# Reordering small operations behind the sparse attention: state weighing around a chunk, off-diagonal products last, keys' transposes a chunk later, memory values signalled by halves

## The chip, the cores and the metric

The kernel runs on the 8 cores of one Trainium2 chip. Each core computes 128 of the 1,024 output rows by itself, and there is no exchange between cores. The metric is the device time in microseconds (us) of the slowest core, as a median over executions. All values are float32. A product of two float32 matrices is made of three matrix products on operands that are split in a rounded high part and a rest (`H` and `L` in the names): high by high, high by rest and rest by high.

## The reference

One layer of a streaming encoder on x of shape (1024, 1024), with a memory of 256 rows. Cut to what matters here:

```python
u = _rms(x, norm_mix)
# one projection, split into three mixers and their gates
y_dsa = dsa_mixer(...)   @ w_br_dsa   # sparse attention, 16 heads
y_swa = swa_mixer(...)   @ w_br_swa   # sliding window attention
y_ssm = mamba2_mixer(...) @ w_br_ssm  # state space mixer, chunked scan
merged = g0 * y_dsa + g1 * y_swa + g2 * y_ssm
x = x + merged @ w_out
# cross attention to the memory
q = _rms((u @ wq).reshape(b, s, XA_HEADS, XA_HEAD_DIM), q_norm)
kv = (m @ wkv).reshape(b, m.shape[1], 2, XA_HEADS, XA_HEAD_DIM)
k, v = _rms(kv[:, :, 0], k_norm), kv[:, :, 1]
x = x + softmax(q k^T * scale) v @ wo
x = x + swiglu_ffn(_rms(x, norm_ffn), w_gate_up, w_down)

# inside the state space mixer
y_diag = einsum(cb * decay_in, x)              # within a chunk
y_off = einsum(cm, prev) * exp(a_cum)          # off-diagonal: state of earlier chunks
y = (y_diag + y_off + xs * d_skip) * silu(z)
```

## The kernel before

**Weights as a stream.** All weight matrices lie in one stream of chunks of 128 x 1024 float32 values (512 KB). SyncE's queue loads each chunk into one of 7 buffers `wraw`, or, for the feed-forward part, into one of 20 (`wffn` and `wraw`); it starts a load when the rest of the chunk that used the buffer before has been made. ScalarE (ACT) rounds the chunk into one of 5 buffers `wH` (line 1186), VectorE (DVE) makes the rest `wL` (line 1615), and TensorE (PE) multiplies with both (line 647 in `gemm`, lines 901 to 903 in `memory`). `w_used` counts the chunks that PE has finished; a rounding waits for the chunk five places back, whose buffer it takes.

**Order.** Each engine has its own instruction list, and the order in each is written out by hand. `round_past(name, less)` on ACT and `rest_past(name, less)` on DVE work off all roundings and rests up to four chunks behind the named matrix, less the given number. `done(engine, name)` waits until PE has finished the named matrix. `free[bank]` counts how often a PSUM bank was read out, and `use_bank` makes PE wait for that.

**Where the change lies.** After the sparse attention PE multiplies with `swa1`, `dsa0`, `dsa1`, then `mem0` (keys of the memory, first half), `ssm0`, `ssm1`, `mem1`, `out0`, `out1`, `mem2` (values of the memory, first half), `xq0`, `xq1` (the queries of the cross attention), `mem3` (second half of the values) and `xo0`, `xo1`; then comes the feed-forward part. Each has four chunks. A chunk of `gemm` is 6 matmuls of 128x512, a chunk of `memory` 12: for each of the two halves of the memory's rows (m = 0, then m = 1) six, into a PSUM bank of its own. Three pieces of small work stand between them:

- State space mixer. `weigh(n)` (DVE, line 1962, n = 0 to 3) multiplies decays with the chunk's products into `tmp`. PE's small matmuls `within(n)` (line 1009) need it, and they are woven into `dsa1`, one after each of its first 16 large matmuls. DVE also scales the off-diagonal products into `q_tok` (line 1979), and adds them to the skip term in `y_tok` (line 1988).
- Keys. `turn_keys` (PE, line 672) transposes the scaled keys `xk`, which DVE scales at line 2048, in 16 transposes between chunks of `mem2`. DVE then copies them to `xkT` (line 2056).
- Memory values and cross attention. ACT copies the two banks of `mem2` to `xv` (line 1545), after which PE may use the banks for `xq0` and `xq1`. In `mem3` PE weaves in the queries' transposes (`turn_queries`) ahead of chunk 2 and the scores (`cross_scores`, line 1090) ahead of chunk 3; the scores need the queries with their gain in `tmp` (DVE, line 2071). DVE copies the two banks of `mem3` to `xv` (line 2081), ACT copies the transposed probabilities to `pT` (line 1564), and PE multiplies `pT` with `xv` (line 1123).

Of the kernel before, what the change touches and what calls it, by code (L numbers as in the profile page):

```python
# [168 lines left out]
def build(nc, ap, out):  # L169
# [8 lines left out]
    with ctx:  # L178
        def sem(name):
            return ctx.enter_context(nc.semaphore(name))  # L180
# [102 lines left out]
        ck_t, ck_cp, kv_pe, kv_rs, kv_out = (sem(x) for x in ("ck_t", "ck_cp", "kv_pe", "kv_rs", "kv_out"))  # L283
        ik, dt_s = sem("ik"), sem("dt_s")
        ix_pe, ix_relu, ix_acc = sem("ix_pe"), sem("ix_relu"), sem("ix_acc")
        tk_set, tk_sum, tk_mag, tk_val, masked, swm_s = (sem(x) for x in ("tk_set", "tk_sum", "tk_mag", "tk_val", "masked", "swm_s"))
        cv_first, cv_tap, cv_out, x_t, x_w, x_own, bt_cp, xs, xs_cp, bc_out = (
            sem(x) for x in ("cv_first", "cv_tap", "cv_out", "x_t", "x_w", "x_own", "bt_cp", "xs", "xs_cp", "bc_out"))
# [36 lines left out]
        def sm_(c, n=1):  # L325
            return small[:, c:c + n]
# [18 lines left out]
        def done(eng, name):  # L345

            eng.wait_ge(w_used, used_by(name))
# [290 lines left out]
        def _(pe):  # L638
# [250 lines left out]
            def memory(i, dst, between):  # L889

                c0, count, n, kn = tiles[f"mem{i}"]
                for c in range(c0, c0 + count):
                    if c - c0 in between:
                        between[c - c0]()
                    lo_ready(pe, c)
                    for m, q in itertools.product(range(MT), range(kn)):
                        if c == c0 and q == 0 and i >= 2:
                            use_bank(pe, f"mem{i}{'ab'[m]}")
                        k = (c - c0) * kn + q
                        w, wl = wH[:, slot(c), q * n:(q + 1) * n], wL[:, slot(c), q * n:(q + 1) * n]  # L900
                        mm(dst[m], mH[:, m, k, :], w, start=(k == 0), stop=False)
                        mm(dst[m], mH[:, m, k, :], wl, start=False, stop=False)
                        last = mm(dst[m], mL[:, m, k, :], w, start=False, stop=(k == KT - 1))
                    last.then_inc(w_used, 1)


# [199 lines left out]
            def memory_values(i, between):  # L1106
                memory(i, (bank_of(f"mem{i}a"), bank_of(f"mem{i}b")), between)

            memory_values(2, {1: turn_tokens, 2: turn_keys})
            gemm("xq0", **from_set(5))  # L1110
            gemm("xq1", **from_set(5))
            memory_values(3, {2: turn_queries, 3: cross_scores})
# [61 lines left out]
        def _(act):  # L1174
# [365 lines left out]
            round_past("mem2", 3)  # L1540
            rounded_set(5)
            round_past("mem2")
            done(act, "mem2")
            for m in range(MT):
                act.activation(xv[:, m, 0:512], bank_of(f"mem2{'ab'[m]}"), ACT.Copy, scale=sm_(MRS + m)).then_inc(free[m], 1)  # L1545

            for i in range(2):
# [56 lines left out]
        def _(dve):  # L1604
# [370 lines left out]
            rest_past("dsa0", 3)  # L1975

            dve.wait_ge(d_st, 1)
            for g in range(GROUPS):
                dve.tensor_tensor(by(q_tok[:, g * 512:(g + 1) * 512], 8), by(ps[:, OFF_BANK[g], :], 8), wide(own[:, 1, 8 * g:8 * g + 8], [P, 8, HD]),
                                  ALU.mult).then_inc(d_off, 1)  # L1980
            rest_past("dsa0", 2)
            for n in range(4):
                weigh(n)

            dve.wait_ge(d_off, GROUPS)
            dve.wait_ge(d_skip, 1)
# [79 lines left out]
                rest_past("xq1", 2 - 2 * half)  # L2066
            dve.wait_ge(c_q, 6)
            dve.tensor_tensor(by(q_tok[:, :], XH), by(q_tok[:, :], XH), wide(sm_(CSS, XH), [P, XH, XD]), ALU.mult).then_inc(c_q, 1)
            rest_past("mem3", 1)
            dve.wait_ge(c_q, 8)  # L2070
            dve.tensor_tensor(tmp[:, 0, :].rearrange("p (h i t) -> p h i t", h=XH, i=2),
                              banks(6).rearrange("p (h i t) -> p h i t", h=XH, i=2),
# [3 lines left out]
            dve.tensor_reduce(sm_(CMX, XH), by(banks(4), XH), AXX, ALU.max).then_inc(c_mx, 1)  # L2076
            dve.wait_ge(c_mx, 1)
            dve.tensor_scalar(sm_(CNEG, XH), sm_(CMX, XH), -XA_SCALE, None, ALU.mult).then_inc(c_mx, 1)
            done(dve, "mem3")
            for m in range(MT):  # L2080
                dve.tensor_scalar(xv[:, m, 512:1024], bank_of(f"mem3{'ab'[m]}"), sm_(MRS + m), None, ALU.mult).then_inc(free[m], 1)
            dve.wait_ge(c_e, XH)
            dve.reciprocal(sm_(CREC, XH), sm_(CSUM, XH)).then_inc(c_fin, 1)
# [104 lines left out]
```

## Time and profile before

| | |
|---|---|
| time, median of 3 runs | 638.39 us (637.16 to 639.01) |
| time of the profiled execution | 637.87 us |
| span of its slowest core (core 6) | 636.0 us |
| spans of the eight cores | 628.2 to 636.0 us (core 5: 633.0) |
| PE matmul busy | 600.1 us, 94% |
| DVE busy | 457.7 us, 72% |
| ACT busy | 414.3 us, 65% |
| moved by DMA | 112.29 MB, mean 177 GB/s |

The span runs from a core's first to its last instruction; the time around it, here 1.9 us, is start and end. Matmuls are pipelined: a row of one gives a duration of about 0.4 us, while the next starts about 0.23 us after it, so distances are read from start to start. The places of the change lie between 405 and 520 us of the span.

### The profile page before, as it was taken

Reading aid. Unit: us, or ns where it says so; the run is one execution under the profiler, and the core shown is the slowest. Engines: PE = TensorE matmul, PEld = TensorE weight load, DVE = VectorE, ACT = ScalarE, POOL = GpSimd, SP = SyncE. Lnnn points to the kernel's source line nnn. Section 1 sums busy time; section 2 is a strip of 40 time slices with the busy share of each in tenths; the row PEclk is TensorE's granted clock in tenths of the full one; section 3 lists DMA queues with packets and bytes.
Section 4 is the critical chain, followed back from the end, with each engine's and each line's share of the span. In section 5 each row is a group of like instructions: output and inputs, shape, how many; then the busy total and the mean of one; then the engine's idle time right before and its main releaser. Section 6 shows DMA issues by size and latency. Waiting matters only on the chain.

```text
span 636.0 us, 8420 instructions; the slowest of 8 cores (628.2 to 636.0 us)
## 1 busy us (share of the span) xinstructions
PE 600.1 (94%) x3167; PEld 507.3 (80%) x3167; DVE 457.7 (72%) x531; ACT 414.3 (65%) x589; POOL 65.3 (10%) x168
## 2 busy tenths in 40 slices
PE   7989999999999999769989999999999989999996
PEld 6989987888888888559788888787867777788885
DVE  3785788543545597797757664799798848899994
ACT  5775565877756257848666554668565536988882
POOL 3111351232211001000021001000000000000000
PEclk9989999999999999998979999999999999999999
DMA  8844663211011039975222330467999846999970
GB/s 237 286 133 111 199 198 92 75 60 40 33 34 44 27 107 267 323 239 167 92 94 100 100 131 3 145 215 250 316 280 338 298 178 220 322 340 319 326 289 33
DMA packets 31704, 112.29 MB, mean 177 GB/s; under 512 B 3760, under 2 KB 4144, under 8 KB 31664
## 3 DMA queue, kind: packets, MB, share of 16 engines
q1 hardware_dynamic: 31664, 111.76, 54.8%
q8 instruction: 25, 0.41, 0.3%
q14 instruction: 15, 0.12, 0.1%
HBM read 111.22 MB, written 0.52 MB: 176 GB/s over the span
## 4 chain that ended last, share of the span: by engine, by line
PE 72%; DVE 15%; DMA 5%; ACT 4%; issue 3%; SPq 0%; DVEq 0%; ACTq 0%
PE ps L647 22%; DVE wL L1615 7%; PE ps L672 6%; PE ps L826 6%; PE ps L827 6%; PE ps L828 6%; PE ps L987 4%; DMA wraw<-in_wstream 3%; PE ps L692 2%; PE ps L694 2%; PE ps L693 2%; PE ps L1157 2%; PE ps L1159 2%; PE ps L1158 2%; PE ps L850 1%
## 5 line engine op out<-in xcount | busy, mean ns | idle before, releaser
L1615 DVE TENSOR_TENSOR wL<-wraw,wH 128x1024 fp32r<-128x1024 f32 x145 | 177.5, 1255 | 16.2 <-ACT wH L1186 13.7
L1186 ACT ACTIVATE wH<-wraw 128x1024 fp32r<-128x1024 f32 x151 | 155.6, 1053 | 30.3 <-PE ps L647 13.4
L1781 DVE SCALAR_TENSOR_TENSOR acc<-ps,pcol,acc 128x1023 f32<-128x1023 f32 (+5 forms) x36 | 41.3, 1148 | 59.4 <-ACT acc L1288 58.6
L826 PE MATMUL ps<-uH,wH 128*128 128x512 f32 x160 | 64.2, 401 | 0.6 <-DVE sc L1730 0.6
L828 PE MATMUL ps<-uH,wL 128*128 128x512 f32 x160 | 63.3, 395 | 0.0
L827 PE MATMUL ps<-uL,wH 128*128 128x512 f32 x160 | 63.2, 395 | 0.0
L647 PE MATMUL ps<-wH,a0H 128*128 128x512 f32 x128 | 53.0, 414 | 8.6 <-DVE wL L1615 8.0
L647 PE MATMUL ps<-wH,a1H 128*128 128x512 f32 (+1 forms) x144 | 56.7, 394 | 2.2 <-ACT xv L1545 0.8
L1615 DVE TENSOR_TENSOR wL<-wffn,wH 128x1024 fp32r<-128x1024 f32 x45 | 52.8, 1221 | 5.5 <-ACT wH L1186 4.1
L647 PE MATMUL ps<-wH,a1L 128*128 128x512 f32 (+1 forms) x144 | 55.3, 384 | 0.0
L647 PE MATMUL ps<-wL,a1H 128*128 128x512 f32 (+1 forms) x144 | 55.3, 384 | 0.0
L647 PE MATMUL ps<-wH,a0L 128*128 128x512 f32 x128 | 52.2, 408 | 0.0
L647 PE MATMUL ps<-wL,a0H 128*128 128x512 f32 x128 | 52.0, 406 | 0.0
L1186 ACT ACTIVATE wH<-wffn 128x1024 fp32r<-128x1024 f32 x45 | 46.5, 1058 | 8.1 <-PE ps L647 4.8
L987 PEld LDWEIGHTS ps<-kvt,pT 128*128 128x128 f32 x256 | 38.6, 197 | 10.3 <-ACT pT L1450 6.6
L1329 ACT ACTIVATE counted<-sc,small 128x1024 f32<-128x1024 f32 x31 | 38.3, 1235 | 5.8 <-POOL small L572 5.6
L987 PE MATMUL ps<-kvt,pT 128*128 128x64 f32 x256 | 36.9, 270 | 3.9 <-ACT pT L1450 2.5
L647 PEld LDWEIGHTS ps<-wH,a0H 128*128 128x128 f32 x128 | 24.4, 191 | 15.8 <-DVE wL L1615 8.3
L826 PEld LDWEIGHTS ps<-uH,wH 128*128 128x128 f32 x160 | 30.1, 188 | 7.9 <-DVE sc L1730 1.0
L828 PEld LDWEIGHTS ps<-uH,wL 128*128 128x128 f32 x160 | 30.1, 188 | 7.2
L827 PEld LDWEIGHTS ps<-uL,wH 128*128 128x128 f32 x160 | 30.1, 188 | 6.9
L1443 ACT ACTIVATE tmp<-tmp,small 128x1024 f32<-128x1024 f32 x16 | 19.9, 1241 | 23.0 <-DVE small L1915 23.0
(323 smaller groups left out, 1264.0 us busy)
## 6 DMA issues: line engine op xcount, KB each, us to landing
wraw<-in_wstream SPq DMA_DIRECT2D x151, 512.0 KB, 6.2
wffn<-in_wstream SPq DMA_DIRECT2D x45, 512.0 KB, 13.6
xin<-in_x_win SPq DMA_DIRECT2D x4, 512.0 KB, 8.8
wraw<-in_wstream SPq DMA_DIRECT2D x4, 344.0 KB, 9.6
kvt<-in_x_win SPq DMA_DIRECT2D x2, 512.0 KB, 8.7
sc<-in_x_win SPq DMA_DIRECT2D x2, 512.0 KB, 8.5
xv<-in_mem SPq DMA_DIRECT2D x2, 512.0 KB, 9.7
sc<-in_bar SPq DMA_DIRECT2D x1, 512.0 KB, 7.3
```

Of the source, the lines that this page charges most:

```text
L647: done = mm(*args, **kwargs)
L672: last = turn(dst[:, k * P:(k + 1) * P], src[:, k * P:(k + 1) * P], ident[:, :])
L692: mm(dst, uH[:, b, k, :], cH[:, k, :], start=(k == 0), stop=False)
L826: mm(dst, w, uH[:, b0:b1, k, :], start=(k == 0), stop=False)
L827: mm(dst, w, uL[:, b0:b1, k, :], start=False, stop=False)
L828: last = mm(dst, wl, uH[:, b0:b1, k, :], start=False, stop=(k == KT - 1))
L987: ins = mm(ps[:, bank_no(f"dv{half}"), o:o + HD], pT[:, u % 2, b * P:(b + 1) * P], kvt[:, b, HD:2 * HD], start=(b == 0), stop=(b == NB - 1))
L1186: act.activation(hi, src, ACT.Copy).then_inc(w_hi, 1)
L1329: act.activation(counted[:, :], sc[:, :], ACT.Sign, scale=sm_(TNEG), bias=sm_(TMAG), accum_out=sm_(TSUM))\
L1443: act.activation(tmp[:, u % 2, :], tmp[:, u % 2, :], ACT.Exp, bias=sm_(DNEG + u), scale=sm_(N_Q + u), accum_out=sm_(DSUM + u))\
L1615: dve.tensor_tensor(lo, src, hi.bitcast(F32), ALU.subtract).then_inc(w_lo_d, 1)
L1781: dve.scalar_tensor_tensor(out=acc[:, t % 2, a + back:S], in0=conv_out(t)[:, 0:S - a - back], scalar=col(CW + tap * XC + j), in1=acc[:, t ...
```

## The change

Four edits, all of them in the order of work or in what a wait waits for; no operation is added or taken out, but for two signals that matmuls send.

1. DVE, state space mixer: two of the four `weigh` come first, ahead of the rest of one weight chunk, the other two behind it, and the scaling of the off-diagonal products comes last. Before, the scaling came first, then the rest, then all four `weigh`.
2. PE: `turn_keys` stands ahead of the fourth chunk of `mem2` in place of the third.
3. DVE: two rests of weight chunks stand ahead of the queries' gain (into `tmp`) in place of three.
4. PE signals `mv_first` with the last matmul of m = 0 in `mem2` and `mem3`; the copy of the first bank waits for that, and the second for the end of the matrix. Before, both waited for the end.

```diff
+                        if i >= 2 and m == 0 and k == KT - 1:
+                            last.then_inc(mv_first, 1)
                     last.then_inc(w_used, 1)
...
-            memory_values(2, {1: turn_tokens, 2: turn_keys})
+            memory_values(2, {1: turn_tokens, 3: turn_keys})
...
-            done(act, "mem2")
             for m in range(MT):
+                if m:
+                    done(act, "mem2")
+                else:
+                    act.wait_ge(mv_first, 1)
                 act.activation(xv[:, m, 0:512], bank_of(f"mem2{'ab'[m]}"), ACT.Copy, scale=sm_(MRS + m)).then_inc(free[m], 1)
...
             dve.wait_ge(d_st, 1)
+            weigh(0)
+            weigh(1)
+            rest_past("dsa0", 2)
+            weigh(2)
+            weigh(3)
             for g in range(GROUPS):
                 dve.tensor_tensor(by(q_tok[:, g * 512:(g + 1) * 512], 8), by(ps[:, OFF_BANK[g], :], 8), wide(own[:, 1, 8 * g:8 * g + 8], [P, 8, HD]),
                                   ALU.mult).then_inc(d_off, 1)
-            rest_past("dsa0", 2)
-            for n in range(4):
-                weigh(n)
...
-            rest_past("mem3", 1)
+            rest_past("mem3", 2)
...
-            done(dve, "mem3")
             for m in range(MT):
+                if m:
+                    done(dve, "mem3")
+                else:
+                    dve.wait_ge(mv_first, 2)
                 dve.tensor_scalar(xv[:, m, 512:1024], bank_of(f"mem3{'ab'[m]}"), sm_(MRS + m), None, ALU.mult).then_inc(free[m], 1)
```

What this does to the order is shown at three places. Line numbers in the changed kernel are up to 11 higher. First VectorE behind the last decays of the state space mixer, where `q_tok<-ps,own` is the scaling of the off-diagonal products and `tmp<-pT,ps` is `weigh`. Before:

```order
L1615 TENSOR_TENSOR wL<-wraw,wH 128x1024 [waits w_hi] x2
L1979 TENSOR_TENSOR q_tok<-ps,own 128x512 [waits d_st]
L1979 TENSOR_TENSOR q_tok<-ps,own 128x512
L1615 TENSOR_TENSOR wL<-wraw,wH 128x1024 [waits w_hi]
L1962 TENSOR_TENSOR tmp<-pT,ps 128x512 [waits d_x,d_g,d_e]
L1962 TENSOR_TENSOR tmp<-pT,ps 128x512 [waits d_e] x3
L1988 TENSOR_TENSOR y_tok<-xk,q_tok 128x1024 [waits st_tr,d_skip,d_off]
```

And the same stretch of VectorE in the changed kernel:

```order
L1621 TENSOR_TENSOR wL<-wraw,wH 128x1024 [waits w_hi] x2
L1968 TENSOR_TENSOR tmp<-pT,ps 128x512 [waits d_g,d_x,d_e,d_st]
L1968 TENSOR_TENSOR tmp<-pT,ps 128x512 [waits d_e]
L1621 TENSOR_TENSOR wL<-wraw,wH 128x1024 [waits w_hi]
L1968 TENSOR_TENSOR tmp<-pT,ps 128x512 [waits d_e] x2
L1990 TENSOR_TENSOR q_tok<-ps,own 128x512 x2
L1996 TENSOR_TENSOR y_tok<-xk,q_tok 128x1024 [waits st_tr,d_skip,d_off]
```

The first `weigh` moved up by three operations; the addition into `y_tok` now stands directly behind the scaling whose result it waits for (`d_off`).

Second TensorE at the end of the second chunk of `mem2` (`mH` and `mL` are the memory). Before, the keys' transposes (`ident,xk`) follow it:

```order
L903 MATMUL ps<-wH,mL 128x512
L672 MATMUL ps<-ident,xk 128x128 [waits k_step]
L672 MATMUL ps<-ident,xk 128x128 x15
L901 MATMUL ps<-wH,mH 128x512 [waits w_lo_d]
L902 MATMUL ps<-wL,mH 128x512
```

In the changed kernel, on TensorE at the end of the third chunk of `mem2`:

```order
L903 MATMUL ps<-wL,mH 128x512
L904 MATMUL ps<-wH,mL 128x512
L673 MATMUL ps<-ident,xk 128x128 [waits k_step]
L673 MATMUL ps<-ident,xk 128x128 x15
L902 MATMUL ps<-wH,mH 128x512 [waits w_lo_d]
```

The transposes moved behind 12 large matmuls, which is one chunk.

Third VectorE in the cross attention, from the scaled queries on (`tmp<-ps,pcol` is the queries' gain, `xv<-ps,small` the copies of the memory values). Before:

```order
L2068 TENSOR_TENSOR q_tok<-q_tok,small 128x1024 [waits c_q]
L1615 TENSOR_TENSOR wL<-wraw,wH 128x1024 [waits w_hi] x3
L2071 TENSOR_TENSOR tmp<-ps,pcol 128x1024 [waits c_q]
L1615 TENSOR_TENSOR wL<-wraw,wH 128x1024 [waits w_hi]
L2076 TENSOR_REDUCE small<-ps 128x4 [waits c_s]
L2078 TENSOR_SCALAR small<-small 128x4 [waits c_mx]
L2081 TENSOR_SCALAR xv<-ps,small 128x512 [waits w_used]
L2081 TENSOR_SCALAR xv<-ps,small 128x512
```

And in the changed kernel, on VectorE:

```order
L2076 TENSOR_TENSOR q_tok<-q_tok,small 128x1024 [waits c_q]
L1621 TENSOR_TENSOR wL<-wraw,wH 128x1024 [waits w_hi] x2
L2079 TENSOR_TENSOR tmp<-ps,pcol 128x1024 [waits c_q]
L1621 TENSOR_TENSOR wL<-wraw,wH 128x1024 [waits w_hi] x2
L2084 TENSOR_REDUCE small<-ps 128x4 [waits c_s]
L2086 TENSOR_SCALAR small<-small 128x4 [waits c_mx]
L2092 TENSOR_SCALAR xv<-ps,small 128x512 [waits mv_first]
L2092 TENSOR_SCALAR xv<-ps,small 128x512 [waits w_used]
```

One rest moved behind the queries' gain, and the two copies now wait for different signals. ACT's two copies of `mem2` changed in the same way.

## Rows read from the trace of the kernel before

**Rows 1.** The page's chain that ended last, by engine, share of the span.

```profile
PE 72%; DVE 15%; DMA 5%; ACT 4%; issue 3%; SPq 0%; DVEq 0%; ACTq 0%
```

**Rows 2.** Chain in order of time, core 6: start us, us, what.

```profile
435.80 11.24 PE ps L647 x48
```

**Rows 3.** Timeline of PE, 411 to 420 us: start, us, instruction, [idle before, releaser].

```profile
411.59 0.39 PE L647 MATMUL ps<-wH,a0H 128*128 128x512 f32 x1
413.82 0.43 PE L1009 MATMUL ps<-bar,tmp 128*128 128x64 f32 x2 [1.84 <-DVE tmp L1962]
...
419.15 0.50 PE L647 MATMUL ps<-wH,a0H 128*128 128x512 f32 x1
```

**Rows 4.** Timeline of DVE, 410 to 420 us.

```profile
410.76 1.28 DVE L1979 TENSOR_TENSOR q_tok<-ps,own 128x512 f32<-128x512 f32 x2
...
413.09 2.48 DVE L1962 TENSOR_TENSOR tmp<-pT,ps 128x512 f32<-128x512 f32 x4
415.48 1.22 DVE L1988 TENSOR_TENSOR y_tok<-xk,q_tok 128x1024 f32<-128x1024 f32 x1
...
417.87 1.22 DVE L1615 TENSOR_TENSOR wL<-wraw,wH 128x1024 fp32r<-128x1024 f32 x1
419.01 0.68 DVE L1902 TENSOR_TENSOR scr<-ps,gates 128x512 f32<-128x512 f32 x1
419.84 0.69 DVE L1905 TENSOR_TENSOR s_tok<-s_tok,scr 128x512 f32<-128x512 f32 x1
```

**Rows 5.** Timeline of PE, 478 to 488 us, third and fourth chunk of mem2.

```profile
478.30 0.40 PE L903 MATMUL ps<-wH,mL 128*128 128x512 f32 x1
479.43 1.97 PE L672 MATMUL ps<-ident,xk 128*128 128x128 f32 x16 [0.73 <-DVE xk L2048]
...
486.56 0.40 PE L903 MATMUL ps<-wH,mL 128*128 128x512 f32 x1
487.73 0.50 PE L647 MATMUL ps<-wH,a1H 128*128 128x512 f32 x1 [0.78 <-ACT xv L1545]
```

**Rows 6.** Timeline of ACT, the copies of mem2.

```profile
486.99 1.26 ACT L1545 ACTIVATE xv<-ps,small 128x512 f32<-128x512 f32 x2 [1.65 <-PE ps L903]
```

**Rows 7.** Timeline of PE, 508 to 518 us: scores, last chunk of mem3, values.

```profile
508.10 0.40 PE L903 MATMUL ps<-wH,mL 128*128 128x512 f32 x1
509.18 3.72 PE L1090 MATMUL ps<-xkT,tmp 128*128 128x256 f32 x16 [0.68 <-DVE tmp L2071]
...
515.30 0.41 PE L903 MATMUL ps<-wH,mL 128*128 128x512 f32 x1
...
516.38 0.66 PE L672 MATMUL ps<-ident,tmp 128*128 128x128 f32 x4 [0.24 <-ACT tmp L1560]
517.41 3.69 PE L1123 MATMUL ps<-xv,pT 128*128 128x256 f32 x16 [0.37 <-DVE xv L2081]
```

**Rows 8.** Timelines of DVE and, last row, ACT, 504 to 517 us.

```profile
504.50 3.49 DVE L1615 TENSOR_TENSOR wL<-wraw,wH 128x1024 fp32r<-128x1024 f32 x3
507.90 1.22 DVE L2071 TENSOR_TENSOR tmp<-ps,pcol 128x1024 f32<-128x1024 f32 x1
...
515.75 1.41 DVE L2081 TENSOR_SCALAR xv<-ps,small 128x512 f32<-128x512 f32 x2 [1.38 <-PE ps L903]
...
516.21 0.61 ACT L1564 ACTIVATE pT<-ps 128x512 f32<-128x512 f32 x1
```

**Rows 9.** SP's weight load issued at 490.5 us on core 6.

```profile
DMA to landing us min/median/max: 5.9/5.9/5.9
```

**Rows 10.** Timeline of ACT on core 5, last rounding ahead of xq1's copy.

```profile
495.04 1.06 ACT L1186 ACTIVATE wH<-wraw 128x1024 fp32r<-128x1024 f32 x1 [0.19 <-DMA wraw<-in_wstream]
```

**Rows 11.** SP's last two weight loads, issued at 598.7 and 600.2 us.

```profile
DMA to landing us min/median/max: 17.6/17.7/17.8
```

**Rows 12.** Timeline of ACT, the last rounding of a weight chunk.

```profile
623.90 1.06 ACT L1186 ACTIVATE wH<-wffn 128x1024 fp32r<-128x1024 f32 x1 [0.31 <-PE ps L1159]
```

**Rows 13.** Busy time by stretch, core 6: PE, PEld, DVE, ACT, POOL, then granted clock.

```profile
320.00:330.00 10.00, 10.00 (x48) 9.03 (x48) 4.04 (x8) 5.73 (x9) 0.22 (x1) 0.66 0.26 77
```

More of the change, by code:

```diff
@@ L285, in build @@
         ix_pe, ix_relu, ix_acc = sem("ix_pe"), sem("ix_relu"), sem("ix_acc")
+        mv_first = sem("mv_first")
         tk_set, tk_sum, tk_mag, tk_val, masked, swm_s = (sem(x) for x in ("tk_set", "tk_sum", "tk_mag", "tk_val", "masked", "swm_s"))
```

## Prediction

> **What bounds the kernel now.** I read the page's chain first: 72% of it is PE and 15% DVE [rows 1]. So a microsecond counts only where PE waits, or where DVE's own list is what PE waits for next. Then I asked the list of waits which idle gaps PE has behind the sparse attention, and read each in the timelines, with what the releasing engine did before. Four of them are the places of this change: 2 us ahead of the small products in `dsa1` [rows 3], two of about 0.9 us ahead of the keys' transposes and ahead of `xq0` [rows 5], and one of 0.9 us ahead of the scores [rows 7]; a fifth, of half a microsecond, stands ahead of the values' product there. Distances are from start to start. Back to back, 48 large matmuls take 11.24 us, 0.23 us each [rows 2]; what a distance has above that is a wait.
>
> **Edit 1, the weighing (DVE around 411 us).** PE starts the first large matmul of `dsa1` at 411.59 and the first small product at 413.82 [rows 3], 2.0 us later than its pace. It waits for `weigh(0)`, which starts at 413.09; ahead of it stand the scaling, 1.28 us from 410.76, and one rest [rows 4]. With the new order `weigh(0)` starts at 410.76 and is done at about 411.45, so this wait goes as a whole. But what is late next? After 12 large matmuls PE needs the rest of `dsa1`'s third chunk. That one is made from 417.87 to 419.09 and PE starts the chunk at 419.15 [rows 3, 4]: already now it starts as soon as it can. Ahead of that rest DVE has the same operations as before in another order, and it never idles between 410.76 and 417.87. Hence PE comes to the chunk at 417.15 and waits 2.0 us there. The stall moves by six microseconds; its price stays. One thing is added: the sum into `y_tok` starts at 415.48 [rows 4] behind `weigh(3)`, from which it needs nothing; now it stands behind the scaling whose result it reads. The pair at 419.01 and 419.84 shows what that costs: the second reads the first's result and starts 0.15 us after its end, while the rest from 417.87 ends at 419.09, 0.08 us after the next start [rows 4]. So each dependence costs 0.22 us of DVE's time. DVE has next to no idle time from here to the set of operands for `ssm0`, for which PE waits at 435.80 [rows 2], so I carry this through: **+0.2 us**. Bounds: -0.1 (had PE some slack) and +0.3.
>
> **Edit 2, the keys' transposes.** PE's last matmul of the chunk ahead starts at 478.30, the transposes at 479.43, waiting for DVE's scaled keys [rows 5]: 1.13 against 0.23, a wait of 0.90 us. Put a chunk later, 12 matmuls or 2.8 us run in the meantime, and the keys are long there. The rests of that chunk exist by then, since DVE makes those of all of `mem2` ahead of the keys. Nothing is behind the transposes that is in a hurry: the copy into `xkT` is needed only by the scores, 25 us later. **-0.90 us.**
>
> **Edit 4 at mem2.** PE's last matmul starts at 486.56 and `xq0` at 487.73 [rows 5]: 1.17 against 0.23, 0.94 us of wait. ACT starts the two copies at 486.99, together 1.26 us [rows 6], so one takes some 0.66, and a copy starts 0.43 after the start of the matmul that releases it. With the early signal the first copy hangs on the matmul six places before the end (1.4 us earlier): 485.17 + 0.43 + 0.66 is 486.26 and with the 0.1 to 0.25 us of a signal still ahead of 486.79, when `xq0` could start. `xq0` needs only that bank, `xq1` comes 5.6 us later. The wait goes: **-0.94 us**. ACT must be free: the one rounding ahead waits for the third chunk of `mem2`, which by edit 2 ends earlier, not later.
> The signal itself rides on a matmul. The last matmul of each chunk already sends one: the 48 matmuls of [rows 2] hold eight such signals and keep their 0.234 us each. I count nothing. The Trainium skill (TensorE: Matmul & The Clock Gate, The cost: per-tile semaphore tail) gives 26.3 ns for each increment sent; by it the two new ones would add 0.05 us to the sum, which is below what any run here can tell.
>
> **Edit 3, the queries' gain.** The scores start at 509.18, 1.08 us after the last matmul ahead: 0.85 us of wait for `tmp` [rows 7]. DVE makes it from 507.90, behind three rests of 3.49 us [rows 8]. One rest fewer brings it 1.1 us forward, more than the wait: **-0.85 us**. The rest that moved back, one of `xo0`, comes in DVE's idle time while PE does the scores (3.72 us, [rows 7]).
>
> **Edit 4 at mem3.** The values' product starts at 517.41, waiting for DVE's two copies, from 515.75 for 1.41 us [rows 7, 8]. With the early signal one copy lies beside the last six matmuls and the other is done at about 516.45. The next bound is near: ACT's copy of the probabilities ends at 516.82 [rows 8], and with 0.2 us of signal the product starts at 517.0. PE's own transposes, from 516.38, are no later. **-0.4 us**; bounds 0.3 and 0.6.
>
> **The sum.** +0.2 - 0.90 - 0.94 - 0.85 - 0.4 = -2.9 us. Each term is a wait of PE with PE's own work on both sides, so they add. Behind the cross attention PE runs the feed-forward part at the pace above; it begins 2.9 us earlier, and so do its loads, whose start hangs on `mem3` and on the rests. The profiled execution took 637.87 us (span 636.0 and 1.9 around it), which gives 635.0; the median of the runs shown is 638.39, 0.5 above the profiled one, so I say **635.5 us**. A measurement of this kernel tells 0.3%, or 1.9 us, from no change: 638.39 - 1.9 is 636.5.
>
> **Rivals.**
> *The transfers take edits 2 and 4 at `mem2` back (1.8 us).* Weight loads are dense around here. If PE asks for weights 1.8 us earlier, they need not be there. On core 6, the slowest, the last chunk that must be rounded ahead of `xq1`'s copy was issued at 490.5 and landed 5.9 us later, at 496.4 [rows 9]; it would be rounded at 495.9, so it may be late by half a microsecond at most, and its issue moves forward with DVE's work. On core 5 the same rounding waits for its transfer already, at 495.04 [rows 10], and the copy of `xq1` is queued on ACT behind it. There the 1.8 us are not to be had, but core 5's span is 3 us shorter. Where the slowest core behaves so, -1.1 remains: 637.4.
> *The early signals do nothing*, because ACT or DVE come to the copies late: -0.9 -0.85 +0.2 = -1.5, or 636.9. Against it: both engines idle ahead of the copies, ACT 1.65 us [rows 6].
> *The stream is the bound of the feed-forward part*, so all is given back: 638.4. For it: the load is issued at 600.2 and takes 17.8 us, so it lands at 618.0 [rows 11]; a queue this long means full transfers. Against it: ACT rounds this chunk at 623.90, and waits for PE, not for the transfer [rows 12]. The reserve of 5.9 us is twice what is asked. The Trainium skill (Perfetto Trace Analysis, Engine Utilization) gives 358 GB/s per core as the share of memory bandwidth; at that rate 512 KB take 1.46 us, more than the 1.40 us in which PE uses up a chunk of six matmuls, so by the page such a part would in the long run follow the transfers.
> *Slower: the clock.* Between 320 and 330 us the granted clock is 0.66 of 2.4 GHz on average [rows 13], a spell at the lower level, 1.2 GHz; it costs 0.34 of 10 us, 3.4 us. One such spell more, brought on by a wait that now lies elsewhere, outweighs the 2.9 us and gives 638.9; it decides from 2.9 us on. Against it: around the 2 us wait of now there is none, and the change leaves one wait of that length and removes three small ones.
>
> **How the numbers follow.** Forecast 0.66, transfers 0.14, no effect of the signals 0.10, stream 0.05, clock 0.05. Forecast and half of what lies at 636.9 make faster by over 0.3% 0.70; the transfers, the stream and the rest make 0.25 within 0.3%; 0.05 slower, though its 638.9 is hardly over the line. Range: upward to the transfers' case, 637.4; downward the bounds of edits 1 and 4 and of the waits' first matmuls (0.34 to 0.5 us long in place of 0.23) give 0.7 us more, and the measurement some tenths: 634.2.
>
> **What would show it.** In the profile after: PE's first small product of `dsa1` without a wait, and a wait of 2 us at `dsa1`'s third chunk for a rest (line 1621), at the same microsecond as before; `y_tok` starting 0.15 us behind the end of the scaling; no wait ahead of the keys' transposes, `xq0` and the scores; 0.4 us between the last transposes and the values' product less than now. From 405 to 435 us the changed kernel should be 0.2 us behind, from 520 on 2.9 ahead. The prediction is wrong if edit 1 gains (PE's pace, not the rests, sets `dsa1`), or if roundings on ACT wait for transfers between 488 and 500 us on the slowest core.

## The result, and the profile after

The changed kernel took 635.46 us (median of 9 runs, the profiled execution 635.56), the kernel before 637.19 us in the 9 runs beside it. Its time over that of the kernel before is **0.9966, with a 95% interval of 0.9952 to 0.9980**: 0.34% or 2.2 us faster, between 1.3 and 3.1 us. (The ratio goes by means; the two medians lie 1.7 us apart.) One of the nine runs took 658.98 us, with a lowered clock on one half of the chip; the ratio leaves it out, and where an experiment below has no ratio, too few runs were free of this, and only its profile is read.

The slowest core of the profiled execution is core 0, with a span of 633.7 us. First the page's chain by engine, to be held against [rows 1]: still PE with DVE behind it.

```profile
PE 73%; DVE 14%; ACT 5%; DMA 5%; issue 2%; POOL 0%; SPq 0%; DVEq 0%; ACTq 0%
```

**Edit 1.** The timeline of PE on core 0 (start, us, instruction, [idle before, releaser]) answers to [rows 3], and that of DVE to [rows 4]:

```profile
414.96 0.48 PE L648 MATMUL ps<-wL,a0H 128*128 128x512 f32 x1
...
415.41 0.48 PE L648 MATMUL ps<-wH,a0L 128*128 128x512 f32 x1
415.73 0.33 PE L1012 MATMUL ps<-bar,tmp 128*128 128x64 f32 x2
418.20 0.51 PE L648 MATMUL ps<-wH,a0H 128*128 128x512 f32 x1 [2.14 <-DVE wL L1621]
...
419.63 0.77 PE L648 MATMUL ps<-wH,a0L 128*128 128x512 f32 x1
420.21 0.52 PE L1012 MATMUL ps<-bar,tmp 128*128 128x64 f32 x2
420.49 0.77 PE L648 MATMUL ps<-wH,a0H 128*128 128x512 f32 x1
```

```profile
409.68 1.28 DVE L1968 TENSOR_TENSOR tmp<-pT,ps 128x512 f32<-128x512 f32 x2
410.87 1.22 DVE L1621 TENSOR_TENSOR wL<-wraw,wH 128x1024 fp32r<-128x1024 f32 x1
412.01 1.28 DVE L1968 TENSOR_TENSOR tmp<-pT,ps 128x512 f32<-128x512 f32 x2
413.20 1.28 DVE L1990 TENSOR_TENSOR q_tok<-ps,own 128x512 f32<-128x512 f32 x2
414.52 1.22 DVE L1996 TENSOR_TENSOR y_tok<-xk,q_tok 128x1024 f32<-128x1024 f32 x1
415.67 1.22 DVE L2000 TENSOR_TENSOR s_tok<-s_tok,gates 128x1024 f32<-128x1024 f32 x1
416.92 1.23 DVE L1621 TENSOR_TENSOR wL<-wraw,wH 128x1024 fp32r<-128x1024 f32 x1
```

The small products now run without a wait, and PE idles 2.14 us ahead of `dsa1`'s third chunk, until DVE has made its rest: the stall moved and did not shrink. Second, look at the last three rows of PE. Large matmuls there follow each other in 0.86 us with the small ones between them; ahead of the wait, on the same core, it was 0.45 us (414.96 to 415.41). The clock is at its lower level. The busy times by stretch (PE, PEld, DVE, ACT, POOL, then granted clock) of cores 0, 3 and 6 of the changed kernel say so:

```profile
405.00:425.00 20.00, 17.86 (x88) 15.21 (x88) 18.14 (x22) 15.40 (x16) 0.00 (x0) 0.91 0.50 168
...
405.00:425.00 20.00, 17.88 (x82) 15.09 (x81) 19.55 (x22) 13.58 (x18) 0.00 (x0) 0.83 0.67 192
...
405.00:425.00 20.00, 17.85 (x94) 14.83 (x93) 19.64 (x22) 13.63 (x17) 0.00 (x0) 1.00 0.65 192
```

A clock of 0.91 on average over 20 us is a spell of some 3.4 us at 1.2 in place of 2.4 GHz (0.09 x 20 x 2 would be 3.6, but 0.91 is rounded), 0.83 is one of 6.8 us, and 1.00 is none.

**Edits 2 and 4 at `mem2`.** PE on core 0, for [rows 5]:

```profile
481.00 0.40 PE L904 MATMUL ps<-wH,mL 128*128 128x512 f32 x1
481.23 1.91 PE L673 MATMUL ps<-ident,xk 128*128 128x128 f32 x16
...
484.17 0.40 PE L904 MATMUL ps<-wH,mL 128*128 128x512 f32 x1
484.40 0.40 PE L902 MATMUL ps<-wH,mH 128*128 128x512 f32 x1
...
485.56 0.40 PE L904 MATMUL ps<-wH,mL 128*128 128x512 f32 x1
485.80 0.40 PE L648 MATMUL ps<-wH,a1H 128*128 128x512 f32 x1
...
498.81 0.50 PE L902 MATMUL ps<-wH,mH 128*128 128x512 f32 x1 [0.46 <-ACTq L1560]
```

Both waits are gone: 0.23 us from the last large matmul to the keys' transposes, 0.24 to `xq0`. The matmul at 484.17 is the last of m = 0, which sends the new signal. The last row is a new one, and ACT's timeline on the same core shows what is behind it (the first two rows answer to [rows 6], the others to [rows 10]):

```profile
484.60 0.69 ACT L1551 ACTIVATE xv<-ps,small 128x512 f32<-128x512 f32 x1 [0.64 <-PE ps L904]
486.00 0.69 ACT L1551 ACTIVATE xv<-ps,small 128x512 f32<-128x512 f32 x1 [0.70 <-PE ps L904]
...
497.08 1.06 ACT L1189 ACTIVATE wH<-wraw 128x1024 fp32r<-128x1024 f32 x1 [0.92 <-DMA wraw<-in_wstream]
498.04 0.67 ACT L1558 ACTIVATE q_tok<-ps,small 128x512 f32<-128x512 f32 x1
```

The first copy of `mem2` starts 1.4 us ahead of the second. But the copy of `xq1` at 498.04 stands in ACT's list behind a rounding that waits 0.92 us for its transfer, and PE's second half of `mem3`'s first chunk needs the bank that this copy frees. The five weight loads issued between 484.5 and 491.3 us on this core took:

```profile
DMA to landing us min/median/max: 8.0/8.3/9.5
```

The one load of [rows 9], on core 6 of before, took 5.9 us. In the same stretch before, from 484 to 492 us, loads took 6.1 to 6.6 us on core 0 and 7.7 to 8.7 on core 5, whose rounding waited even then [rows 10].

**Edits 3 and 4 at `mem3`.** PE and DVE on core 0, for [rows 7, 8]:

```profile
507.36 3.62 PE L1093 MATMUL ps<-xkT,tmp 128*128 128x256 f32 x16
...
515.04 3.69 PE L1126 MATMUL ps<-xv,pT 128*128 128x256 f32 x16
```

```profile
505.75 1.22 DVE L2079 TENSOR_TENSOR tmp<-ps,pcol 128x1024 f32<-128x1024 f32 x1
...
512.39 0.75 DVE L2092 TENSOR_SCALAR xv<-ps,small 128x512 f32<-128x512 f32 x1
513.78 0.75 DVE L2092 TENSOR_SCALAR xv<-ps,small 128x512 f32<-128x512 f32 x1 [0.64 <-PE ps L904]
```

Neither the scores nor the values' product wait. And ACT's last rounding of a weight chunk waits for PE as before [rows 12], so the stream has not become the bound:

```profile
621.59 1.06 ACT L1189 ACTIVATE wH<-wffn 128x1024 fp32r<-128x1024 f32 x1 [0.32 <-PE ps L1162]
```

**All eight cores.** One row of one core can't tell a moved wait from a lost one. So I took from PE's timelines, on each core, the distances between seven marks, from start to start: the transposes of the sparse attention's output (on which `swa1`, `dsa0` and `dsa1` follow), `ssm0`, the transposes of the rows ahead of `mem2` and `xq0`, the queries' transposes, the values' product and `xo0`. Mean of the cores, and in brackets the lowest and the highest:

```
us from start to start            before                 changed
output's transposes to ssm0       36.34 (35.92-36.60)    36.54 (36.04-38.30)   edit 1
rows' transposes to xq0           12.91 (12.85-12.98)    11.21 (10.94-12.47)   edits 2, 4
xq0 to queries' transposes        16.92 (16.89-17.07)    17.02 (16.79-17.82)
queries' transposes to values     12.76 (12.73-12.78)    11.40 (11.37-11.43)   edits 3, 4
xo0 to the end                   112.99 (112.94-113.05) 113.00 (112.93-113.04)
output's transposes to the end   236.60 (236.13-237.08) 233.88 (233.00-236.75)
```

The mean core gained 2.7 us; the five cores without a spell of low clock gained 3.0 (233.00 to 233.22 against 236.13 to 236.17 on the three such cores of before). The three others took 233.79 (core 5), 234.91 (core 0) and 236.75 us (core 3).

### The profile page after: what moved, and what is told of

Its sections match the earlier page's. It is cut to its first block, busy times and chain, and to the rows that moved or that the text cites. A ratio compares the mean times of both kernels' runs of the same rounds, so it can differ in the third digit from the quotient of the medians.

```text
span 633.7 us, 8421 instructions; the slowest of 8 cores (625.9 to 633.7 us)
## 1 busy us (share of the span) xinstructions
PE 601.5 (95%) x3167; PEld 509.0 (80%) x3167; DVE 457.7 (72%) x531; ACT 414.5 (65%) x589; POOL 65.5 (10%) x168
## 4 chain that ended last, share of the span: by engine, by line
PE 73%; DVE 14%; ACT 5%; DMA 5%; issue 2%; POOL 0%; SPq 0%; DVEq 0%; ACTq 0%
PE ps L648 22%; DVE wL L1621 6%; PE ps L673 6%; PE ps L827 6%; PE ps L829 6%; PE ps L828 6%; PE ps L990 4%; DMA wraw<-in_wstream 3%; PE ps L1160 2%; PE ps L1161 2%; PE ps L1162 2%; PE ps L693 2%; PE ps L695 2%; PE ps L694 2%; PE ps L851 1%
## 5 line engine op out<-in xcount | busy, mean ns | idle before, releaser
L648 PE MATMUL ps<-wL,a0H 128*128 128x512 f32 x128 | 53.4, 417 | 0.0
L1332 ACT ACTIVATE counted<-sc,small 128x1024 f32<-128x1024 f32 x31 | 38.3, 1235 | 5.9 <-POOL small L573 5.6
```

Source lines behind the costliest of these rows:

```text
L648: done = mm(*args, **kwargs)
L1332: act.activation(counted[:, :], sc[:, :], ACT.Sign, scale=sm_(TNEG), bias=sm_(TMAG), accum_out=sm_(TSUM))\
```

## The experiments

All kernels are compared by this table's distances. Where a ratio is given, it is to the kernel before on the same chip. Theory A is the prediction's: the four edits act on PE's waits apart from each other, and edit 1 only moves one. What the trace after adds (B): the moved wait makes the clock spells dearer, and loads that come late take part of edit 4 back.

**e1, edit 1 alone.** To the kernel before:

```diff
+            weigh(0)
+            weigh(1)
+            rest_past("dsa0", 2)
+            weigh(2)
+            weigh(3)
             for g in range(GROUPS):
                 dve.tensor_tensor(by(q_tok[:, g * 512:(g + 1) * 512], 8), ...
-            rest_past("dsa0", 2)
-            for n in range(4):
-                weigh(n)
```

> The kernel before with edit 1 alone (weighing first, off-diagonal scaling last). Theory A (VectorE's list paces this stretch, the stall only moves): PE waits 2 us at the third chunk of dsa1 instead of at the first small product; from the transposes of the sparse attention's output to ssm0 the undisturbed cores take 36.06 us against 35.93 before, and the time is 0.1 to 0.2 us above before, ratio 1.000 (0.998 to 1.002). Rival B (the edit takes a real wait away): that stretch becomes 2 us shorter and the time falls by 2 us, ratio 0.997. Rival C (the longer wait, 2.1 us in place of 1.8, more often brings a spell of half clock on the slowest core): ratio 1.002 to 1.003.

Measured: ratio 1.001 (0.9996 to 1.0024). To `ssm0` 36.90 us in the mean, against 36.34: 36.05 to 36.06 on the three cores without a spell (+0.13), 36.8 to 36.9 on three with 3.4 us of low clock, 38.2 and 38.3 on two with 6.8 us. All other distances are those of before. On core 4, PE's wait and the busy times by stretch:

```profile
412.61 0.79 PE L647 MATMUL ps<-wH,a0H 128*128 128x512 f32 x1 [2.13 <-DVE wL L1615]
```

```profile
405.00:425.00 20.00, 17.87 (x82) 15.13 (x81) 19.13 (x23) 13.57 (x19) 0.00 (x0) 0.83 0.73 215
```

So edit 1 gains nothing, and costs 0.13 us on cores without a spell and 0.6 us in the mean of all (0.5 to the end).

**e2, edits 2, 3 and 4 without edit 1.** The changed kernel with the first edit taken back (the diff above, the other way).

> The changed kernel without edit 1: edits 2, 3 and 4. Theory A: all of the gain is here. On undisturbed cores from the residual's transposes in mem2 to xq0 11.0 us (12.9 before), from the queries' transposes to the scores 3.74 (4.54), from there to the values' product 7.68 (8.23), in all 3.2 us; on the slowest core a little comes back where weight loads are late, so the time is 2.2 to 3.2 us below before, ratio 0.9955 (0.995 to 0.9965). Rival B (edit 1 carries part of the gain): ratio nearer to 1 than the changed kernel's 0.9966, about 0.998.

Measured: ratio 0.9952 (0.9930 to 0.9974). To `ssm0` 36.34 us, as before to the hundredth; the end 233.40 us behind the first mark, 3.2 less than before and 0.5 less than the changed kernel. With e1's +0.5 the parts add up: -3.2 + 0.5 is -2.7. The ratio lies 0.0014 below that of the changed kernel, which the two intervals can't tell apart; the 0.5 us is read from the two profiles, and rests on how many cores had a spell in each.

**e3, edits 2 and 3 alone.** To the kernel before:

```diff
-            memory_values(2, {1: turn_tokens, 2: turn_keys})
+            memory_values(2, {1: turn_tokens, 3: turn_keys})
...
-            rest_past("mem3", 1)
+            rest_past("mem3", 2)
```

> Before with edits 2 and 3 only, no early signals. Theory A: the waits add singly. Residual's transposes to xq0 11.95 us (12.9 before, 11.0 changed), queries' transposes to scores 3.74, scores to values' product still 8.23; 1.7 us below before, ratio 0.9973. Rival: without the early signal the wait ahead of the keys' transposes comes back as a longer wait for the copies, then the first stretch stays near 12.9 and the ratio near 0.999.

Measured, from the profile (no ratio): rows' transposes to `xq0` 11.94 us (11.87 to 12.01), queries' transposes to the values 11.82 (11.79 to 11.84). PE on core 0 still has the two waits that edit 4 is to take:

```profile
482.34 0.51 PE L647 MATMUL ps<-wH,a1H 128*128 128x512 f32 x1 [0.78 <-ACT xv L1545]
...
511.05 3.69 PE L1123 MATMUL ps<-xv,pT 128*128 128x256 f32 x16 [0.33 <-DVE xv L2081]
```

Edit 2 is worth 12.91 - 11.94 = 0.97 us, edit 3 12.76 - 11.82 = 0.94; of e2's distances edit 4 then has 11.94 - 10.98 = 0.96 at `mem2` and 11.82 - 11.41 = 0.41 at `mem3`. What e3 adds besides: on three cores `xq0` to the queries' transposes takes 17.9 to 19.3 us in place of 16.9. Loads come late there without edit 4 too, and so the first mark to the end is only 1.4 us less than before in the mean, not the 1.7 expected. The fastest single execution took 635.22 us, the profiled one 638.96.

**e4, two rests earlier.** If B is right, the 2 us wait at `dsa1`'s third chunk must be broken up, not moved. To the changed kernel, on DVE (and on ACT the roundings that these rests need, ahead of two copies):

```diff
             weigh(2)
             weigh(3)
+            rest_past("dsa0", 1)
+            rest_past("dsa0")
             for g in range(GROUPS):
...
+            round_past("dsa0")
             read_out(act, "gate0", "gate5")
```

> The changed kernel with the roundings and rests of dsa1's third and fourth chunk moved up, ahead of the off-diagonal scaling on VectorE and ahead of swa1's copy on ScalarE; the same operations in another order. Theory A (VectorE's list up to the operands of ssm0 is the bound): PE waits neither at the small products nor at dsa1's third chunk, comes about 2 us earlier to the end of dsa1, and then waits 2 to 2.5 us at ssm0; from the attention's output to ssm0 still 36.0 to 36.2 us on undisturbed cores, ratio to the changed kernel 1.000. Rival B (what PE waits for is only the order of the rests): that stretch falls to 34 us. Rival C (the 2 us wait at dsa1 triggers the half-clock spells near 418 us): with the wait gone from there the spells vanish or move to ssm0, and the slowest core gains 0.5 to 1 us.

Measured: ratio 0.9958 (0.9923 to 0.9993). To `ssm0` 36.06 us on all eight cores (36.04 to 36.07), and the granted clock from 405 to 425 us is 1.00 on all of them. PE's waits on core 4, and its clock:

```profile
407.70 0.47 PE L648 MATMUL ps<-wH,a0H 128*128 128x512 f32 x1 [1.06 <-issue]
417.96 0.47 PE L902 MATMUL ps<-wH,mH 128*128 128x512 f32 x1 [0.90 <-DVE wL L1622]
430.81 0.47 PE L648 MATMUL ps<-wH,a1H 128*128 128x512 f32 x1 [0.63 <-DVE a1L L1900]
```

```profile
405.00:425.00 20.00, 18.04 (x95) 14.80 (x94) 19.57 (x22) 13.47 (x18) 0.00 (x0) 1.00 0.73 205
```

DVE's work is the same, and `ssm0` comes when it came in the changed kernel without a spell (36.05); three waits of 1.06, 0.90 and 0.63 us stand where one of 2.12 and one of 0.45 us (ahead of `ssm0`) were on core 4 of the changed kernel. The wait for `ssm0` of 2 to 2.5 us that was expected is spread over all three. For the first the profile names no releaser; ACT's copy that frees `swa1`'s bank for `dsa1`, held up by the two added roundings, ends at 407.60, 0.1 us ahead of it. Only what the clock took is gained, 0.5 us in the mean, too little for the ratio to show. It is not the whole: `xq0` to the queries' transposes took 16.79 to 18.70 us on these cores, 17.44 in the mean.

**e5, copies ahead of roundings.** For the other loss. On ACT, to the changed kernel: the copies that free PE's banks stand ahead of the roundings that may wait for a transfer.

```diff
-            round_past("mem2")
+            round_past("mem2", 1)
             for m in range(MT):
                 if m:
+                    round_past("mem2")
                     done(act, "mem2")
...
-                round_past(f"xq{i}")
+                round_past(f"xq{i}", 2 * i)
                 done(act, f"xq{i}")
...
+            round_past("xq1")
             act.wait_ge(c_q, 4)
```

> The changed kernel with three roundings of weight chunks moved on ScalarE from ahead of a copy to behind it: the last of mem2's set goes behind the first copy of mem2, and the last two of xq1's set behind the copy of xq1. Theory T (a late weight load costs time only because the copy PE waits for is queued behind the rounding that waits for the load): from xq0 to the queries' transposes all cores take 16.8 to 17.0 us where the changed kernel had up to 17.8 and the variants 18.3, and no core has more than 11.1 us from the residual's transposes to xq0; ratio to before 0.9945 to 0.996, 0.3 to 1 us below the changed kernel. Rival (the loads themselves are short and PE waits for weights in any order): the same cores are late by the same amounts, now with PE waiting for a rest of mem3 in place of the copy.

Measured, from the profile (no ratio): `xq0` to the queries' transposes 16.86 to 16.89 us on seven of eight cores, 17.65 on one, where the changed kernel had 16.79 to 17.82 (and 16.89 to 18.09 on this chip, in e8); rows' transposes to `xq0` 10.93 to 11.07 on all. ACT on core 0 waits for the transfer as before, but the copy of `xq1` waits for PE alone:

```profile
490.51 1.06 ACT L1189 ACTIVATE wH<-wraw 128x1024 fp32r<-128x1024 f32 x1 [0.80 <-DMA wraw<-in_wstream]
491.80 1.06 ACT L1189 ACTIVATE wH<-wraw 128x1024 fp32r<-128x1024 f32 x1 [0.23 <-DMA wraw<-in_wstream]
494.51 0.69 ACT L1559 ACTIVATE q_tok<-ps,small 128x512 f32<-128x512 f32 x1 [1.65 <-PE ps L648]
```

Late transfers cost PE little once no copy that PE needs is queued behind them. The one core at 17.65 (core 7) shows what is left, the rival of the expectation: PE waits 0.62 us at `mem3`'s first chunk, for a rest. The fastest single execution took 635.00 us, that of the kernel before on this chip 637.35. The clock spells at `dsa1` are untouched: six of eight cores have one.

**e6, one product on GpSimd.** To take work from DVE in place of moving it: the product of the sliding window's gate (`merged` in the code, `s_tok` in the rows, 1.22 us at 415.67 on DVE above) goes to the idle GpSimd.

```diff
+            def gated_sliding():
+                pool.wait_ge(g_sig, 2)
+                read_out(pool, "swa0", "swa1")
+                pool.tensor_tensor(merged[:, :], merged[:, :], gates[:, D:2 * D], ALU.mult).then_inc(g_swa, 1)
...
+            rest_past("dsa0", 1)
             dve.wait_ge(g_sig, 2)
             read_out(dve, "swa0", "swa1")
-            dve.tensor_tensor(merged[:, :], merged[:, :], gates[:, D:2 * D], ALU.mult).then_inc(g_swa, 1)
             dve.wait_ge(g_swa, 1)
-            rest_past("dsa0", 1)
```

The rest of `dsa1`'s third chunk moves ahead of DVE's wait for GpSimd, so this wait can't hold it up.

> The changed kernel with one multiplication of 128x1024, the sliding attention's gate (1.15 us of VectorE's list between the skip sum and the third rest of dsa1), given to GpSimd, which idles there; its own operations of this shape take 1.9 us. Theory A (VectorE's list paces the stretch): from the attention's output to ssm0 34.9 to 35.0 us on undisturbed cores (36.05 in the changed kernel), and PE waits 1 us at dsa1's third chunk in place of 2.1; 1.1 us faster than the changed kernel, ratio to before 0.995. Rival (another wait, for the gate or for the operands through ScalarE, takes its place): the stretch stays at 36 us. The half-clock spells near 418 us should become rarer if the 2 us wait brings them on.

Measured, from the profile (no ratio): to `ssm0` 36.62 us on the one core without a spell, 0.56 more than the changed kernel without a spell, where 1.1 less was expected, and 38.16 in the mean. GpSimd, DVE and PE on core 3:

```profile
405.34 2.38 POOL L631 TENSOR_TENSOR s_tok<-s_tok,gates 128x1024 f32<-128x1024 f32 x1 [27.37 <-ACT gates L1509]
...
405.77 3.03 DVE L2002 TENSOR_TENSOR y_tok<-xk,q_tok 128x1024 f32<-128x1024 f32 x1
408.72 1.21 DVE L1627 TENSOR_TENSOR wL<-wraw,wH 128x1024 fp32r<-128x1024 f32 x1
...
409.98 0.51 PE L654 MATMUL ps<-wH,a0H 128*128 128x512 f32 x1 [2.68 <-DVE wL L1627]
```

DVE's addition took 3.03 us in place of 1.22, on all eight cores. It ends at 408.80, 1.08 us behind GpSimd's end at 407.72: so it seems not to have run at a lower speed, but to have stood until GpSimd was nearly done. GpSimd's own product took 2.38 us, not the 1.9 expected. The 1.8 us that this costs are more than the 1.2 us taken off DVE. PE waits 2.68 us in place of 2.14, and seven cores have a spell, five of them 6.8 us long.

**e7, e4, e5 and e6 together.** In this order of DVE's list, GpSimd's product meets two scalings that read PSUM, and only the end of it an addition.

> The changed kernel with the three rearrangements together: rests of dsa1 early, copies ahead of roundings, the gate on GpSimd. If they act singly: stretch to ssm0 34.9 us on all cores, no half-clock spell between 400 and 430 us, xq0 to the queries' transposes at most 17.0 us; about 1.5 to 2.5 us faster than the changed kernel on the slowest core, ratio to before 0.993. If the faster PE only meets late loads earlier, the gain of the first stretch comes back as longer waits for loads between 440 and 500 us, and the ratio stays at 0.996.

Measured, from the profile (no ratio): to `ssm0` 35.65 to 35.69 us, `xq0` to the queries' transposes 16.87 to 16.89, the end 232.51 to 232.94, on all eight cores: 3.9 us less than before in the mean. GpSimd and DVE on core 0:

```profile
410.69 2.76 POOL L631 TENSOR_TENSOR s_tok<-s_tok,gates 128x1024 f32<-128x1024 f32 x1 [28.30 <-ACT gates L1510]
...
411.13 1.28 DVE L2001 TENSOR_TENSOR q_tok<-ps,own 128x512 f32<-128x512 f32 x2
412.45 2.08 DVE L2007 TENSOR_TENSOR y_tok<-xk,q_tok 128x1024 f32<-128x1024 f32 x1
```

The two scalings beside GpSimd take their 1.28 us; the addition ends at 414.53, again 1.08 us behind GpSimd's end (413.45). With it 0.4 us are gained up to `ssm0` against e4, where 1.1 was expected. No core has a spell between the first mark and `ssm0`. On cores 2 and 3 the clock was lowered for 160 us, but ahead of the first mark, so these distances don't show it.

**e8, the changed kernel again.**

> The changed kernel unaltered, on the same chip as the three variants, as their measure. Per core: spells of half clock between 412 and 424 us on some cores and not on others; where they are, the stretch to ssm0 is 36.9 us (one unit) or 38.3 us (two), else 36.05; late loads between 480 and 500 us on one to three cores. Ratio to before 0.996 to 0.997.

Measured: ratio 1.0033 (0.9907 to 1.0160), too wide to tell anything. To `ssm0`, on six cores (the clock of cores 2 and 3 was at 0.81 for long behind `xo0`, and they are left out), 36.68 us (36.06 to 36.81), the end 234.11 behind the first mark: 2.5 less than before. Seven of the eight have a spell behind the wait in `dsa1`.

**e9, e4 and e5 together, without GpSimd; e10, e7 again; e11, the changed kernel a third time.** One chip, shared runs of the kernel before.

> The changed kernel with the rests of dsa1's last two chunks early and the copies ahead of the roundings, the gate left on VectorE. From what the parts showed: stretch to ssm0 36.05 us on all cores, no half-clock spell between 400 and 430 us, xq0 to the queries' transposes 16.9 us on all; from the attention's output to the end 233.0 us on every core, where the kernel before had 236.1 to 237.1 and the changed one 233.0 to 236.8. Ratio to before 0.994 (0.993 to 0.996). If the slowest core's lateness lies elsewhere (ahead of 400 us), the ratio is that of the changed kernel, 0.996 to 0.997.

> As the one before, with the gate on GpSimd too: 0.4 us less up to ssm0 (35.68 us), 232.6 us to the end on every core. Ratio to before 0.9935 (0.9925 to 0.9955).

> The changed kernel unaltered, as measure on this chip: ratio to before 0.9966 as first measured, spells of half clock near 416 us on some cores.

Measured: e9 has a ratio of 0.9956 (0.9874 to 1.0038), the other two have none; the fastest single executions were 634.01 (e9), 632.91 (e10) and 635.66 us (e11), and 635.69 for the kernel before. On the six cores of each profile whose clock was not lowered for long:

```
us, mean (lowest-highest)      to ssm0              xq0 to queries' tr.  first mark to the end
e9, rests and copies           36.06 (36.05-36.08)  16.92 (16.87-17.12)  233.04 (232.96-233.20)
e10, and GpSimd                35.66 (35.62-35.68)  17.24 (16.86-18.62)  233.04 (232.55-234.51)
e11, the changed kernel        36.94 (36.05-38.23)  17.24 (16.80-17.77)  234.20 (233.08-234.99)
```

By the profile e9 is 1.2 us ahead of the changed kernel on the same chip, and 3.6 ahead of the kernel before in the first table, and its cores are nearly alike. Core 1 of e10 took 18.62 us from `xq0` on, with PE waiting at `mem3`'s first chunk for a rest, not for a copy:

```profile
492.04 0.50 PE L908 MATMUL ps<-wH,mH 128*128 128x512 f32 x1 [1.43 <-DVE wL L1630]
```

So e5's order shortens late loads' effect and does not rule it out. In the profiles with edits 2 to 4, `xq0` to the queries' transposes took more than 17.0 us on 27 of 46 cores with the copies in the changed kernel's place (after, e2, e4, e6, e8, e11), and on 4 of 28 with the copies first (e5, e7, e9, e10). That e9 or e10 is faster than the changed kernel in time is not shown.

## Why the prediction was right, and which parts of it were not

The prediction was 635.5 us, of 638.39: 2.9 us less, a ratio of 0.9955. Measured were 2.2 (1.3 to 3.1) and 0.9966: on the forecast's side, faster by just over 0.3%, though the interval (0.20 to 0.48%) does not settle that it is more than 0.3%. That 635.5 stands so near the 635.46 measured is luck: the kernel before took 637.19 in its nine runs, 1.2 less than the 638.39 started from, and the gain between medians is 1.7, 1.2 less than the 2.9. Term by term, with the distances of the cores without a spell for edit 1 and e3's split for the rest:

- **Edit 1, +0.2 us: +0.13.** The mechanism held as written: no wait at the first small product, one of 2.14 us at the third chunk, released by the rest of line 1621. The size was a little off. The addition into `y_tok` starts at 414.52, 0.04 us behind the end of the scaling and 1.32 us behind its start, not 0.15 behind its end; a pair of such operations that do not depend on each other follow in 1.19 (412.01 to 413.20). The dependence costs 0.13 us, where 0.22 was taken from [rows 4].
- **Edit 2, -0.90 us: -0.97.** The wait ahead of the transposes went, and they run in 1.91 in place of 1.97 us; an instruction behind a wait is longer itself, which the term left out.
- **Edit 4 at `mem2`, -0.94 us: -0.96.** The signal came as early as worked out; the added signal does not show in PE's pace (0.23 us from 484.17, the matmul that sends it, to 484.40, and 0.24 in `mem3`, 511.95 to 512.19).
- **Edit 3, -0.85 us: -0.94**, 0.1 of it in the scores themselves, 3.62 us long without a wait ahead and 3.72 with it.
- **Edit 4 at `mem3`, -0.4 us: -0.41.**

These make -3.15 us, and the cores without a spell gained 3.0. The forecast of 2.9 is a little short of that, and still 0.7 above the time's 2.2, because two rivals that it priced as cases of all or nothing hold in part, on some cores.

**The clock.** This is the argument of the prediction that failed: "around the 2 us wait of now there is none". It was read on core 6, where it is true. On cores 1, 3, 4, 5 and 7 of the same profile the granted clock from 405 to 425 us is 0.91. Cores 1 and 6 of before:

```profile
405.00:425.00 20.00, 18.39 (x89) 15.72 (x90) 19.17 (x22) 13.82 (x19) 0.00 (x0) 0.91 0.65 226
...
405.00:425.00 20.00, 18.14 (x94) 14.95 (x93) 18.17 (x24) 15.39 (x16) 0.00 (x0) 1.00 0.54 165
```

Behind the wait at the first small product a spell followed on 14 of 24 cores (before, e2, e3), each 3.4 us long, and cost 0.66 us: PE takes 1.2 us more to `mem0`, and gets 0.55 back where it waits for DVE ahead of `ssm0`. Behind the moved wait a spell followed on 26 of 38 cores (after, e1, e5, e8, e11), cost 0.8 us where it was 3.4 long, and 2.2 where it was 6.8, on seven of them. In e6, where the moved wait is 2.68 us long, it followed on seven of eight. In the mean of all these cores, e6 left out, `ssm0` comes after 36.31 us behind the first wait and 36.85 behind the moved one. So edit 1 costs more than DVE's 0.13: 0.5 us in e1's mean, and 0.5 between the changed kernel and e2. The price of the rival was wrong too, 3.4 us for one spell; behind this wait the longest took 2.2.

**The transfers.** They take back less than the 1.8 us of the rival, and where it said. The prediction had named its own sign of being wrong, roundings on ACT that wait for transfers between 488 and 500 us on the slowest core, and the sign came: on core 0, the slowest, four of them wait, the last for 0.92 us. The price that the rival put on it did not come, as such a wait took only part of the 1.8 us. On core 0 0.9 us went in `xq0` to the queries' transposes, by a copy queued behind a rounding whose chunk was late; on core 3 1.4 us ahead of `xq0`:

```profile
482.85 1.06 ACT L1189 ACTIVATE wH<-wraw 128x1024 fp32r<-128x1024 f32 x1 [1.51 <-DMA wraw<-in_wstream]
483.81 1.25 ACT L1551 ACTIVATE xv<-ps,small 128x512 f32<-128x512 f32 x2
```

These are ACT's rows on core 3: both copies of `mem2` run together behind the rounding, so on this core the early signal did nothing. e5 bears the cause out: with the copies ahead, roundings wait for transfers on all eight cores and seven lose nothing. In the mean of its eight cores the changed kernel lost 0.3 us so: 0.23 ahead of `xq0` (11.21 against 10.98 in e2) and 0.10 behind it. In e3, without any early signal, three cores lost 1 to 2.4 us at `xq1`, so part of this is not of edit 4's making; how much the changed kernel adds to it these runs don't settle.

**From cores to the time.** The time is that of one core, mostly one that is late at the first mark. Core 6 of before passed it at 399.87 us and needed 236.13 more; core 0 of the changed kernel passed it at 398.79 and needed 234.91 (core 5, at 399.21, needed 233.79). Of the 2.3 us between the two spans 1.2 lie behind the mark, and 1.1 ahead of it, where nothing was changed and where each execution differs. The mean over the cores, 2.7 us, is the better measure of the change, and its agreement with the ratio's upper half is as much as nine runs can tell. **The stream** (638.4) did not happen: `xo0` to the end is 112.99 and 113.00 us. That **the signals do nothing** holds for core 3 at `mem2` alone.

## What to carry to other kernels

A stall that is moved in front of another engine's unchanged list is not shortened; follow the releasing engine's own timeline to the next thing that is due, as for `dsa1`'s third chunk, before a gain is booked. A wait is worth breaking up even where its sum stays, if the clock drops behind it; and to know whether it drops, read the granted clock of that stretch on all cores, not on the slowest. An operation whose result PE waits for should not stand in a list behind one that waits for a transfer, even where the trace of today shows the transfer on time.

## What the runs showed of the hardware

**The clock behind a wait of PE.** After one wait of 1.8 to 2.1 us here, the granted clock dropped to the lower level on 40 of 62 cores; where the same stall was split into waits of at most 1.1 us (e4, e7, e9, e10) on none of 28. (Two cores each of e9, e10 and e11, whose clock was lowered for long, are left out.) This is what went together in twelve profiles at one place, not a rule for other places.

**GpSimd beside DVE.** Two float32 operations with both inputs in SBUF, one on each, hardly overlap: DVE's took 3.03 us (e6) and 2.08 us (e7) in place of 1.22 and ended 1.08 us behind GpSimd's in both, while DVE's scalings, with one input in PSUM, kept their 1.28 us for the two. GpSimd's product took 2.38 us in e6 and 2.76 in e7, where it began 0.5 us ahead of the end of two of DVE's rests (408.86 to 411.21), which have both inputs in SBUF. The Trainium skill (SBUF — State Buffer, Who interferes with whom) has this as an exclusive lock on a shared port pair, which blocks a DVE instruction with two SBUF inputs against a GpSimd instruction that reads SBUF, with the issue order deciding who waits; these rows agree with it.
